# Expert rows weighted at their eviction, their places loaded one expert ahead, and a token's two rows added by a constant pair matrix

**Profiler page.** One profiled execution on the slowest core, in us unless ns is written; L12 is line 12 of the kernel. 1 busy time (PEld: TensorE's weight loads), 2 busy tenths in 40 slices (PEclk: granted clock), 3 DMA queues, 4 the chain that ended last, 5 costly groups with the idle time before them and its releaser, 6 DMA issues.

```text
span 1282.3 us, 17725 instructions
## 1 busy us (share of the span) xinstructions
PE 1213.0 (95%) x7058; PEld 923.6 (72%) x7058; DVE 666.9 (52%) x903; ACT 541.0 (42%) x850; POOL 200.3 (16%) x230
## 2 busy tenths in 40 slices
PE   4999999999999999998899999999999999999986
PEld 2677877777777987896766666657667887777762
DVE  2428433222162213213577641354777988888867
ACT  4533322111273135216333332121547777877742
POOL 2113200020000010002200021000163222323230
PEclk9999999999999999998899999999989999999999
DMA  9653222274534452557799995621689999999963
GB/s 335 245 214 108 81 66 66 66 240 146 215 117 130 172 208 105 180 190 263 274 347 384 380 332 193 203 107 33 218 278 321 378 373 375 370 373 378 372 229 119
DMA packets 128922, 294.47 MB, mean 230 GB/s; under 512 B 10016, under 2 KB 10144, under 8 KB 125080
## 3 DMA queue, kind: packets, MB, share of 16 engines
q1 hardware_dynamic: 111112, 243.57, 54.0%
q0 software_dynamic: 17744, 49.96, 11.0%
HBM read 270.44 MB, written 30.42 MB: 235 GB/s over the span
## 4 chain that ended last, share of the span: by engine, by line
PE 67%; DMA 19%; issue 4%; ACT 3%; DVE 3%; POOL 3%; POOLq 1%; SPq 0%; ACTq 0%; DVEq 0%
PE psum L1040 14%; PE psum L1042 14%; PE psum L1041 14%; DMA arena<-slots_d 9%; PE psum L1028 5%; PE psum L1102 5%; DMA arena<-in_cache_kv_w_dram 5%; DMA arena<-h2d,arena 3%; PE psum L1449 2%; PE psum L1283 2%; PE psum L1356 2%; PE psum L1055 1%; POOL slots_d L958 1%; POOL arena L977 1%; ACT arena L1665 1%
## 5 line engine op out<-in xcount | busy, mean ns | idle before, releaser
L1040 PE MATMUL psum<-part,part 128*128 128x512 f32 (+1 forms) x1088 | 437.0, 402 | 6.0 <-DVE part L2545 2.3
L1041 PE MATMUL psum<-part,part 128*128 128x512 f32 (+1 forms) x1088 | 428.9, 394 | 0.0
L1042 PE MATMUL psum<-part,part 128*128 128x512 f32 (+1 forms) x1088 | 428.6, 394 | 0.0
L1040 PEld LDWEIGHTS psum<-part,part 128*128 128x128 f32 (+1 forms) x1088 | 219.4, 202 | 61.2 <-issue 13.7
L1042 PEld LDWEIGHTS psum<-part,part 128*128 128x128 f32 (+1 forms) x1088 | 219.4, 202 | 42.6
L1041 PEld LDWEIGHTS psum<-part,part 128*128 128x128 f32 (+1 forms) x1088 | 219.6, 202 | 38.5
L2505 DVE TENSOR_TENSOR part<-arena,part 128x2048 fp32r<-128x2048 f32 x96 | 218.3, 2290 | 34.1 <-ACT part L1900 32.6
L1900 ACT ACTIVATE part<-arena 128x2048 fp32r<-128x2048 f32 x94 | 178.7, 1918 | 36.1 <-DMA arena<-in_w_down_dram 16.4
L1665 ACT ACTIVATE arena<-psum 128x512 f32<-128x512 f32 (+4 forms) x127 | 73.4, 598 | 273.0 <-PE psum L1042 223.3
L1999 DVE TENSOR_TENSOR part<-arena,part 128x2048 fp32r<-128x2048 f32 x42 | 96.0, 2299 | 141.4 <-PE psum L1102 118.3
L1028 PE MATMUL psum<-cst,arena 128*128 128x128 f32 (+2 forms) x746 | 103.8, 285 | 30.5 <-ACT arena L1693 9.7
(11 more groups left out here) (308 smaller groups left out, 1105.0 us busy)
## 6 DMA issues: line engine op xcount, KB each, us to landing
arena<-in_w_in_dram SPq DMA_DIRECT2D x34, 1024.0 KB, 5.4
arena<-in_cache_kv_w_dram SPq DMA_DIRECT2D x16, 2048.0 KB, 12.2
arena<-in_w_gate_dram SPq DMA_DIRECT2D x32, 1024.0 KB, 9.7
arena<-in_w_up_dram SPq DMA_DIRECT2D x32, 1024.0 KB, 8.9
arena<-in_w_down_dram SPq DMA_DIRECT2D x32, 1024.0 KB, 10.2
arena<-in_w_ada_dram SPq DMA_DIRECT2D x8, 2048.0 KB, 7.7
arena<-in_cache_kv_w_dram SPq DMA_DIRECT2D x16, 1024.0 KB, 9.7
arena<-in_w_ada_dram SPq DMA_DIRECT2D x8, 1024.0 KB, 14.4
```

The costliest lines, as they stand in the source:

```text
L1040: nc.tensor.matmul(out_, hi, w_hi, start=start, stop=False)
L1041: nc.tensor.matmul(out_, hi, w_lo, start=False, stop=False)
L1042: last_product[0] = nc.tensor.matmul(out_, lo, w_hi, start=False, stop=stop)
```

**Starting point.**

| what | value |
|---|---|
| time, median of 3 runs | 1282.19 us (1280.95 to 1283.69) |
| the profiled execution | 1284.0 us, span in the trace 1282.3 us, mean granted clock of TensorE 0.984 |
| 970 to 1228 us (the experts' loop) | PE busy 253.16 of 258 us, DMA share 1.00, 361 GB/s |
| 1228 to 1246 us (the last expert) | PE busy 14.09 of 18 us, DMA share 0.55 |
| 1246 to 1283 us (the tail) | PE busy 26.29, VectorE 26.19, ScalarE 8.04 of 37 us, DMA share 0.41 |
| reading back `yd` (line 1011) | issued 1240.56, first product of the tail 1245.70 us |
| a product of the tail (lines 1640, 1641, 1644) | 0.86 us in the chain of waits, as two instructions |
| products into 64 of 128 output columns, 256 wide (line 1102) | 544 instructions, together 64.7 us busy, 384 ns each |

**Task.**

```python
def hier_moe(h, w_rg, b_rg, w_re, b_re, w_gate, w_up, w_down):
...
    weights = jax.nn.softmax(e_top, axis=-1) * g_prob
    expert = g_idx * MOE_EXPERTS_PER_GROUP + e_idx
    combine = jnp.einsum('nk,nke->ne', weights, jax.nn.one_hot(expert, MOE_EXPERTS, dtype=jnp.float32))
    hg = jnp.einsum('nd,edf->nef', x, w_gate)
    hu = jnp.einsum('nd,edf->nef', x, w_up)
    act = (jax.nn.silu(hg) * hu).astype(jnp.float32) * combine[:, :, None]
    y = jnp.einsum('nef,efd->nd', act.astype(x.dtype), w_down)
...
    x = x + gt2[:, None, :] * hier_moe(h, w_rg, b_rg, w_re, b_re, w_gate, w_up, w_down)
# then, with shift and scale from the conditioning c:
    y = xf * lax.rsqrt(jnp.mean(jnp.square(xf), axis=-1, keepdims=True) + EPS)
    y = y * gain * (1.0 + scale) + shift
```

**Modification.** The places of an expert's rows (`dest_u`: token, row of `yd`, weight) are loaded during the expert before. ScalarE multiplies each row by its weight at the eviction of every expert, where before it did so for the last expert alone. `yd` is read back with 128 of its rows to a tile, and a constant 128 x 64 matrix `pair_sum` (ones at 2t and 2t+1) adds the two rows of 64 tokens into one half of the output's partitions. The last expert's product stays. The variance in the final norm is scaled and shifted inside ScalarE's square root, where before VectorE did it.

```diff
--- before.py
+++ after.py
@@ -363,7 +363,7 @@
         row_u = stat[:, 570:580].bitcast(U32).rearrange("p (k i) -> p k i", k=2)
         slot_u = stat[:, 580:586].bitcast(U32).rearrange("p (b n) -> p b n", b=2)
         dest_u = stat[:, 586:592].bitcast(U32).rearrange("p (b n) -> p b n", b=2)
-        last_w = stat[:, 586:592].rearrange("p (b n) -> p b n", b=2)[:, 1, 2:3]
+        dest_w = stat[:, 586:592].rearrange("p (b n) -> p b n", b=2)[:, :, 2:3]
         last_tok = stat[:, 632:633]
         RT0 = KEPT0 + 6 * CH + D
 
@@ -397,7 +397,8 @@
 
         LAST_BANKS = ((0, 1), (2, 3), (4, 7), (5, 6), (0, 1))
         yg = at(0, TILES, 2, D)
-        spread = at(TILES * 2 * D, 3, TILES, P)
+        spread, pair_sum = at(TILES * 2 * D, TILES, P), at(TILES * 2 * D + TILES * P, P // 2)
+        eps_col = stat[:, 634:635]
         junk_end = at(3 * SLOT, D)
         zeros = at(KEPT0 + D, D)
 
@@ -450,7 +451,7 @@
             "x_filled", "x_hi", "x_lo", "gate_read", "gate_filled", "sg_done", "up_read", "up_filled", "ac_done"))
         at_filled, at_hi, at_lo, y0_filled, y1_filled, y0_out, y1_out, e_hi, e_lo = (sem(n) for n in (
             "at_filled", "at_hi", "at_lo", "y0_filled", "y1_filled", "y0_out", "y1_out", "e_hi", "e_lo"))
-        sq3, var3, sqrt3, y_done, y_final = (sem(n) for n in ("sq3", "var3", "sqrt3", "y_done", "y_final"))
+        sq3, sqrt3, y_done, y_final = (sem(n) for n in ("sq3", "sqrt3", "y_done", "y_final"))
         yg_in = [sem(f"yg_in{i}") for i in range(TILES)]
         x2_done, y_zero, y_zeroed, spread_done, y_gathered, y_gated = (sem(n) for n in (
             "x2_done", "y_zero", "y_zeroed", "spread_done", "y_gathered", "y_gated"))
@@ -981,25 +982,26 @@
 
                 pool.dma_start(dest_u[:, par, :], slots_d[bass.ds(row, CAP), :]).then_inc(dest_in[par], 16)
 
-            def scatter(row, after, par):
-
-                load_places(row, par)
+            def scatter(following, after, par):
+
                 pool.wait_ge(dest_in[par], after * 16)
                 pool.wait_ge(y0_out, after * 2 + par)
                 pool.wait_ge(y1_out, after * 2 + par)
 
                 pool.wait_ge(y_out[1 - par], after * 16 if par == 0 else after * 16 + 16)
                 waited()
+                load_places(following, 1 - par)
                 pool.indirect_dma_start(yd, bass.IndirectOffsetOnAxis(ap=dest_u[:, par, 1:2], axis=0),
                                         yb[:, par, :], None, bounds_check=2 * TOK - 1, oob_is_err=False
                                         ).then_inc(y_out[par], 16)
 
+            pool.dma_start(dest_u[:, 0, :], slots_d[0:CAP, :]).then_inc(dest_in[0], 16)
             with pool.Fori(0, rounds * PAIRS - 1) as it:
                 for par in range(2):
                     fetch(it + 1 + par, 1 - par, it * 4 + 2 * par + 4, it + 1)
-                    scatter(((it % PAIRS) * 2 + par) * EROWS + (it // PAIRS) * CAP, it + 1, par)
-            scatter((E_ALL - 2) * EROWS + (rounds - 1) * CAP, rounds * PAIRS, 0)
-            load_places((E_ALL - 1) * EROWS + (rounds - 1) * CAP, 1)
+                    following = ((it + par) % PAIRS) * 2 + 1 - par
+                    scatter(following * EROWS + ((it + par) // PAIRS) * CAP, it + 1, par)
+            scatter((E_ALL - 1) * EROWS + (rounds - 1) * CAP, rounds * PAIRS, 0)
             pool.wait_ge(xg_in[0], rounds * (PAIRS * 16) + 16)
             pool.wait_ge(y_out[0], rounds * (PAIRS * 16) + 16)
             pool.wait_ge(y_out[1], rounds * (PAIRS * 16))
@@ -1008,7 +1010,7 @@
             waited()
             for i in range(TILES):
                 n = ROWS[i]
-                pool.dma_start(yg[0:n, i, :, :], yd[2 * i * P:2 * (i * P + n), :].rearrange("(p k) n -> p k n", k=2)
+                pool.dma_start(yg[:, i, 0:2 * n // P, :], yd[2 * i * P:2 * (i * P + n), :].rearrange("(h p) n -> p h n", p=P)
                                ).then_inc(yg_in[i], 16)
             pool.wait_ge(kv_out, 16 * KV_OUTS[-1])
             pool.wait_ge(vout, 16)
@@ -1637,11 +1639,12 @@
                     pe.wait_ge(y_gated, 2)
                 for c in range(2):
                     u, cols = psum[0:n, LAST_BANKS[i][c], :], slice(c * CH, (c + 1) * CH)
-                    nc.tensor.matmul(u, spread[0:n, 0, i, 0:n], yg[0:n, i, 0, cols], start=True, stop=False)
-                    nc.tensor.matmul(u, spread[0:n, 1, i, 0:n], yg[0:n, i, 1, cols], start=False, stop=False)
+                    for h in range(2 * n // P):
+                        nc.tensor.matmul(psum[64 * h:64 * h + 64, LAST_BANKS[i][c], :], pair_sum, yg[:, i, h, cols],
+                                         start=True, stop=False)
                     if i == 0:
                         pe.wait_ge((y0_out, y1_out)[c], rounds * (2 * PAIRS) + 1)
-                    nc.tensor.matmul(u, spread[:, 2, i, 0:n], yb[:, 1, cols], start=False, stop=True).then_inc(y_gathered, 1)
+                    nc.tensor.matmul(u, spread[:, i, 0:n], yb[:, 1, cols], start=False, stop=True).then_inc(y_gathered, 1)
 
         @block.scalar
         def _(act):
@@ -1912,12 +1915,13 @@
                 act.wait_ge(gate_filled, n + 1)
                 nc.scalar.activation(sg, psum[:, 2, :], ACT.Silu).then_inc(sg_done, 1)
 
-            def result(par, done, after, scale=1.0):
+            def result(par, done, after):
                 act.wait_ge(y_out[par], after * 16)
+                act.wait_ge(dest_in[par], after * 16)
                 for c, (filled, out_) in enumerate(((y0_filled, y0_out), (y1_filled, y1_out))):
                     act.wait_ge(filled, done + 1)
                     nc.scalar.activation(yb[:, par, c * CH:(c + 1) * CH], psum[:, 5 + c, :], ACT.Copy,
-                                         scale=scale).then_inc(out_, 1)
+                                         scale=dest_w[:, par, :]).then_inc(out_, 1)
 
             prime(act, 1, y0_out, y1_out)
             prime(act, 6, e_hi)
@@ -1965,16 +1969,17 @@
             high(4, last * 16)
             hidden_high(last)
             high(5, last * 16)
-            act.wait_ge(dest_in[1], rounds * (PAIRS * 16))
-            result(1, last, rounds * PAIRS, last_w)
+            result(1, last, rounds * PAIRS)
+            act.wait_ge(spread_done, 1)
             for i in range(TILES):
                 n = ROWS[i]
                 act.wait_ge(x2_done, i + 1)
                 if i:
                     act.wait_ge(sq3, i)
                 nc.scalar.activation(junk_end[0:n, :], x1[0:n, i, :], ACT.Square, accum_out=ss[0:n, i:i + 1]).then_inc(sq3, 1)
-                act.wait_ge(var3, i + 1)
-                nc.scalar.activation(rs[0:n, i:i + 1], rs[0:n, i:i + 1], ACT.Sqrt).then_inc(sqrt3, 1)
+                act.wait_ge(sq3, i + 1)
+                nc.scalar.activation(rs[0:n, i:i + 1], ss[0:n, i:i + 1], ACT.Sqrt, scale=1.0 / D,
+                                     bias=eps_col[0:n, :]).then_inc(sqrt3, 1)
 
         @block.vector
         def _(dve):
@@ -2580,10 +2585,10 @@
 
             dve.wait_ge(dest_in[1], rounds * (PAIRS * 16))
             own(V.tensor_copy(last_tok, dest_u[:, 1, 0:1]))
+            own(V.memset(eps_col, EPS))
+            V.tensor_tensor(pair_sum, c_("ident")[:, 0::2], c_("ident")[:, 1::2], ALU.add)
             for i in range(TILES):
-                for k, w in enumerate((w1, w2)):
-                    V.tensor_scalar(spread[:, k, i, :], c_("ident"), w[:, i:i + 1], None, ALU.mult)
-                ins = V.tensor_scalar(spread[:, 2, i, :], c_("iota"), float(P * i), last_tok, ALU.add, ALU.is_equal)
+                ins = V.tensor_scalar(spread[:, i, :], c_("iota"), float(P * i), last_tok, ALU.add, ALU.is_equal)
             ins.then_inc(spread_done, 1)
             scale_gain(1)
 
@@ -2612,10 +2617,6 @@
                     add_experts(i)
                 if i:
                     last_norm(i - 1)
-                if i < TILES:
-                    n = ROWS[i]
-                    dve.wait_ge(sq3, i + 1)
-                    V.tensor_scalar(rs[0:n, i:i + 1], ss[0:n, i:i + 1], 1.0 / D, EPS, ALU.mult, ALU.add).then_inc(var3, 1)
 
 
 # ---- launch: one core; inputs and outputs as the reference has them ----
```

**Estimate beforehand.** It took TensorE as nearly always busy in the loop, repeatedly waiting only for gathered rows, and VectorE as setting the tail's pace. 1282.2 - 3.3 (tail) - 1.9 (loop) = 1277.0 us, range 1274.3 to 1279.8 us.

**Effect.** New time over old: 1.0032, so close to no change.

| what | before | after |
|---|---|---|
| median of 20 runs each, taken in turn | 1279.86 us (1275.82 to 1286.49) | 1283.38 us (1279.69 to 1288.84) |
| ratio | | 1.0032, 95% interval 1.0018 to 1.0045 |
| the profiled execution | 1284.0 us, span 1282.3 us | 1283.37 us, span 1281.7 us |
| first weight load issued in the loop to ScalarE's last eviction | 291.9 us (953.05 to 1244.95) | 297.7 us (950.46 to 1248.14) |
| ScalarE's last eviction to the end of the span | 37.4 us | 33.6 us |

The changed kernel is slower, by 0.32% or about 4 us, where 5 us less were forecast. The two spans cannot be set against each other as they are: the profiled execution of before took 1284.0 us, 4 us above the median of its 20 runs, and it reached the loop 2.6 us later than the profile after. So stretches are compared here, each from one kernel's own start. The loop lost 5.8 us, the tail gained 3.8 us.

A forecast was written before the change was run, and what follows sets the result against it.

The forecast's parts named there:

- a gain in the tail (3.3 us): Behind the expert loop: earlier reading back, overlapping pair products and a shorter norm together give 3.3 us.
- a gain in the loop (1.9 us): Loop over 16 experts: gathered rows land before TensorE asks; 1.9 us in the sum, from a counted 1.5 to 2.4.
- load of places: Loop, GpSimd: idle 6.52 us until the places land; loading one expert ahead takes 6.5 us out of its serial steps.
- I count 1.5 to 2.4 us: Loop: gain from TensorE's seven waits for gathered rows, 2.4 us in all, when the gather lands earlier.
- may keep some: Loop: the weight traffic, which keeps the DMA engines full, may keep some of the 1.5 to 2.4 us gain.
- a half tile of products: Tail, TensorE: pair products in different column halves overlap, 1.3 us for 1.72, so about 2.15 us a half tile for 2.58.
- the first tile's second half: Tail: reaches VectorE near 1249.3 rather than 1251.16, so VectorE's wait of 1.88 us nearly vanishes.
- 0.07 a tile: Tail, VectorE: its pace of 5.3 us a tile hardly changes, 0.07 us less for the variance.
- 0.3 at the end: Tail, VectorE: 0.3 us less at the end.
- The base of the sum: Whole kernel: the time of 1282.2 us before the change, from which the two gains are subtracted.
- The strongest way to the other side: Loop: gathers and scatters delay weights 0.3 us an expert, column halves don't overlap; 4.8 us against 1.7, about 1285; slower 0.05.

The follow-up runs named there:

- the tail alone: Kernel before's loop (places loaded just ahead of the scatter) with the change's tail, first fifteen experts' weights left out: 1278.41 us, ratio 0.9992 (0.9974 to 1.0009) to before.

**Why the prediction was wrong.**

The forecast was 1277.0 us, 5 us faster, with a 0.83 chance of faster; measured were 1283.4 us against 1279.9 us, 0.32% slower. The main cause is a wait that the forecast left out, of about 6 us: the first expert's.

**The step that failed: the new wait of the eviction was put at nothing.** The sum has a gain in the tail (3.3 us) and a gain in the loop (1.9 us) and no cost. It treated the load of places as GpSimd's alone, as 6.5 us that loading one expert ahead takes out. But with every expert weighted at its eviction, ScalarE needs the places before it can evict, and for the first expert there is no expert before in which to load them: the list is itself written by ten scatters just ahead of the loop, the load goes out at 967.2 us behind them, and ScalarE stands until 972.3 us, 9.45 us where it stood 4.31 us for another transfer. Behind it in ScalarE's order wait the turned tokens and the weights' high parts, so TensorE idles 7.7 us (before: 2.3 us), no weight buffer comes free, and 16.1 us pass between two weight loads that lay 9.9 us apart. (The page "PSUM — Partial Sum Buffer" of the Trainium skill, Engine vs sequencer instructions, calls ScalarE's queue strict FIFO; the trace agrees, with the turned tokens at 973.45 and the weights' high parts at 974.40 us, both behind the eviction at 972.30 us.) The two traces put 6.6 us there, and after it the lag stays flat: 3.98 us at the silu behind the wait, 4.09 us twelve experts later. With the first expert alone left unweighted, ScalarE's wait was 4.6 us, TensorE's 2.6 us, and the ratio to before went from 1.0032 to 1.0003; with the loop of the change and the tail of before it was 1.0056.

**The second step that failed: "I count 1.5 to 2.4 us" for the gathers.** This was the gain that loading the places early should bring, by letting the next expert's rows land before TensorE asks. The mechanism was right, the worth was not. TensorE's seven waits for gathered rows, 2.4 us, did vanish, but an expert takes 18.58 us before (1039.21 to 1206.44 us over nine) and 18.59 us after. The weights' transfers set this pace: with 256 KB more an expert it became 19.05 us, and ScalarE waits for weights 24.5 us in these nine experts before and 24.8 us after, against 0.4 and 0.5 us in three experts that took 18.0 us each. Of the waits that went, part came back as others: in the nine experts TensorE waited 2.1 us for gathered rows before, and after 0.6 us for split weights and 0.7 us for split hidden rows. The places loaded ahead and nothing else gave a ratio of 1.0005 (0.9988 to 1.0022). The DMA share of 1.00 in the page before was the sign; the prediction named it ("may keep some") and took 0.5 us off for it.

**The tail, "3.3 us", was near in size, and partly by luck.** From ScalarE's last eviction to the end the trace has 33.6 us after and 37.4 us before, 3.8 us less: 1.1 us from the earlier reading back (36.3 us with the loop of the change and the tail of before) and 2.7 us from the pair matrix and the shorter norm (34.7 us with the tail alone). The mechanisms were the forecast ones: a half tile of products took 2.06 us where 2.15 were forecast and 2.58 measured before, and VectorE took 5.24 us a tile. But the terms that the forecast names make about 2.5 us, not 3.3: 1.9 to the first tile's second half, 0.07 a tile in five tiles, 0.3 at the end. And VectorE's wait of 1.88 us ahead of that second half didn't nearly vanish: it was 1.37 us, as a half tile every 2.06 us against 0.69 us of VectorE's work leaves it. About 1 us came from a wait that the forecast doesn't name, ahead of the second tile's second half, 1.16 us before and 0.19 after.

**The base of the sum was high.** 1282.2 us was the median of three runs; the median of twenty was 1279.9 us. This doesn't change the sign.

**The strongest way to the other side** named another cause: earlier gathers that collide with the weights, 0.3 us in every expert. From the first wait on, the lag between the two traces moved by 0.1 us in twelve experts. That its 1285 us lie nearer to the measured time is luck.

**What stays open.** Without the first wait the tail's 3.8 us should show as a ratio of 0.997. Two kernels had the places loaded ahead, the new tail and no such wait: with the first expert unweighted the ratio was 1.0003 (0.9990 to 1.0016), with fifteen unweighted 0.9991 (0.9977 to 1.0006). Their traces show where time went missing. From the second expert's silu to the third's they take 22.5 us, as before does (22.1) and the change doesn't (28.7). But the three experts behind take 56.7 and 56.6 us, where before and the change take 54.1 us; so of the 6.2 us that the first wait gave back, about 2.6 us were lost again. From there to the last eviction all four kernels take 204.5 to 205.7 us. With the places ahead and nothing else these three experts took 56.5 us. So the new loop, where it isn't held up at its first expert, loses some 2.5 us in the next three; why wasn't tried, and these are single profiles.

**What to carry to other kernels.**

When data is needed one step earlier in a loop, look at the first round, where there is no step before to fetch it in: here one wait of an in-order engine there cost more than all that the change gained behind it. Before counting an engine's waits as gain, look at what else is full: here the DMA engines were at a share of 1.00, and 2.4 us of TensorE's waits vanished without shortening an expert. And don't expect a removed stall to come back whole: of the 6.2 us here 2.6 were lost again in the next three experts.

**What was not expected of the hardware.**

The load of an expert's index list, 1.5 KB through GpSimd's queue, took 6.2 us from issue to landing in the changed kernel's loop at the median (3.0 to 7.4 us; the load of places, as large, 4.9 us), while the weights kept the DMA engines full. The Trainium skill's page "DMA: Bandwidth & Descriptors" (Anatomy of one DMA — SWDGE (gpsimd) path) puts the fixed cost of a DMA near 2 us; under this load the trace shows three times that.

An eviction of 128 x 512 from PSUM with the scale read from SBUF took 0.69 us, with a constant scale 0.59 us. The page "ScalarE: Activation LUTs" of the Trainium skill (What ACT_TABLE_LOAD costs) gives some 93 ns for such a pointer operand, and the trace agrees with 0.10 us.
